# Hybrid decoder block with expert retrieval: tokens of tiles 2 and 3, convolution sums and the sine table read from PSUM, and tile 0 taken ahead of tile 1

### What does this kernel compute?

```python
def conv_module(a, b, dw_w, dw_b, ln_g, ln_b, proj_w):
    h = a * jax.nn.sigmoid(b)
    h = lax.conv_general_dilated(h, dw_w[:, None, :], ...) + dw_b        # 31 taps, 512 channels
    h = jax.nn.silu(layernorm(h, ln_g, ln_b))
    return h @ proj_w

def retention(q, k, v, g, proj_w):          # rotary on q and k, 4 heads, chunks with decay
    ...
    return (o * silu(g)) @ proj_w

def peer(xn, w_q, sub_keys, u_tab, v_tab):  # 8 heads, 128 + 128 keys, 16384 experts, top 16
    q = (xb @ w_q).reshape(PEER_BLOCK, PEER_HEADS, 2, PEER_DKEY // 2)
    s = jnp.einsum("thpd,hpkd->thpk", q, sub_keys)
    s_top, i_top = lax.top_k(s, PEER_TOPK)
    ...
    gate = jax.nn.softmax(c_top, axis=-1)
    u = jnp.take(u_tab, expert, axis=0)
    act = jax.nn.gelu(jnp.einsum("thkd,td->thk", u, xb))
    return jnp.einsum("thk,thkd->td", gate * act, jnp.take(v_tab, expert, axis=0))

def reference(...):
    h = concatenate([meta, x]);  xn = rmsnorm(h);  a, b, q, k, v, g, gate_c, gate_r = split(xn @ w_in)
    merged = sigmoid(gate_c) * conv_module(a, b, ...) + sigmoid(gate_r) * retention(q, k, v, g, ...)
    h = h + merged @ w_out
    h = h + peer(rmsnorm(h), ...)
    return rmsnorm(h)[:, N_META:]
```

### What was edited?

- Dots: for tiles 2 and 3 ScalarE copies the tile's tokens into two PSUM banks (`place_rows`), and the dots read the tokens there and not in SBUF. Those banks are no longer used by the background products; the products of the last scores turn over three banks. The dots of tiles 0 and 1 are as before.
- First pass: the running sums of the 31 taps are kept in the same two PSUM banks (the last tap writes to SBUF); the sine table is copied to the last bank and read there, and the rotation's middle product goes back to the PSUM bank of its head. 60 taps and not 44 are done ahead of the gates. Up to the convolution's end the other products turn over five banks.
- Start: the low part of the meta tokens is taken from PSUM, and the first product (`b`, 0) begins with the high parts alone.
- Order: after `wo` of tile 0 come its normalisation, its transposes (`zT`), and the queries, scores and routing of its first heads; `wo` of tile 1 follows them, and `cp` 1 of tile 1 follows `wo` of tile 0.
- Rings: the regions of `u_ring` and `v_ring` are exchanged; the v ring now lies over the weights of w_out. GpSimd waits for `rp` of tile 1 before the first group, and for the last `wo` of tile 1 before the first v gather.

```diff
...
@@ -68,7 +69,7 @@
-    units = [("xT", 0, 0, "act")] + [("xT", t + 1, i, "dve") for t in FIRST for i in range(2)]
+    units = [("xT", 0, 0, "dve")] + [("xT", t + 1, i, "dve") for t in FIRST for i in range(2)]
     units += [("b", c, 0, "act") for c in range(CT)]
...
@@ -191,12 +194,13 @@
     plan, holder, count, turn = {}, {}, {"act": 0, "dve": 0, "scaled": 0}, 0
+    conv_ends = first_units().index(("var", 0, 0, "act"))
     rest = [step[2:6] for step in background() if step[1] == "unit"]
...
             turn = 0
-        bank = 2 + turn % (BANKS - 3) if beside else turn % (BANKS - 1 if stage in ("zT", "wqA", "sA") else BANKS)
+        bank = 2 + turn % (3 if stage in ("wq", "s") else BANKS - 3) if beside else turn % (FRONT_BANKS if n <= conv_ends else BANKS - 1 if stage in ("zT", "wqA", "sA") else BANKS)
         turn += 1
...
@@ -366,8 +370,8 @@
-        u_ring = at_word(ring0, SLOTS * D).rearrange("p (s d) -> p s d", s=SLOTS)
-        v_ring = at_word(ring0 + SLOTS * D, SLOTS * D).rearrange("p (s d) -> p s d", s=SLOTS)
+        u_ring = at_word(ring0 + SLOTS * D, SLOTS * D).rearrange("p (s d) -> p s d", s=SLOTS)
+        v_ring = at_word(ring0, SLOTS * D).rearrange("p (s d) -> p s d", s=SLOTS)
         turn_at = words["TURN"][0]
@@ -413,7 +417,12 @@
-        banks = [ctx.enter_context(nc.psum_tensor(f"bank{i}", [P, N], f32))[:, :] for i in range(BANKS)]
+        banks = [ctx.enter_context(nc.psum_tensor(f"bank{i}", [P, N], f32))[:, :] for i in range(FRONT_BANKS)]
+        token_rows = ctx.enter_context(nc.psum_tensor("token_rows", [P, 2 * N], f32))[:, :]
+        banks += [token_rows[:, 0:N], token_rows[:, N:2 * N]]
+        banks.append(ctx.enter_context(nc.psum_tensor("bank7", [P, N], f32))[:, :])
+        conv_sum = token_rows.rearrange("p (c t) -> p c t", c=CT)
+        sin_bank = banks[BANKS - 1][:, 0:LA]
         bank_e, bank_w = banks[BANKS - 1][:, 0:TOP], banks[BANKS - 1][:, 2 * TOP:3 * TOP]
...
@@ -609,14 +620,25 @@
-
-                    pe.wait_ge(wlo_ready, p + 1)
                     _, high, low = piece(p)
...
+                        pe.wait_ge(whi_ready, 1)
+                        pe.wait_ge(xhi_ready, 2 * NA + 1)
+                        for k in range(KD):
+                            nc.tensor.matmul(bank[:, 0:b - a], high[:, k, cols], xhi[:, k, a:b], start=k == 0, stop=False)
                         wait_emptied(pe, "xT", NA, 1)
+                        for k in range(KD):
+                            nc.tensor.matmul(bank[:, 0:b - a], high[:, k, cols], xlo[:, k, a:b], start=False, stop=False)
+                        pe.wait_ge(wlo_ready, 1)
+                        for k in range(KD):
+                            last = nc.tensor.matmul(bank[:, 0:b - a], low[:, k, cols], xhi[:, k, a:b], start=False, stop=k == KD - 1)
+                        last.then_inc(unit_done, 1)
+                        continue
+
+                    pe.wait_ge(wlo_ready, p + 1)
                     product(bank[:, 0:b - a], [pair for k in range(KD) for pair in products(
@@ -826,12 +848,11 @@
             pe_unit("mT", 0, 0, 0)
-            both("cp", 1)
+            pe_unit("cp", 0, 1, 0)
             both("wo", 0)
+            pe_unit("cp", 1, 1, 0)
+            pe_unit("zT", 0, 0, 0)
             pe_unit("mT", 1, 0, 0)
-            pe_unit("wo", 0, 1, 0)
-            pe_unit("zT", 0, 0, 0)
-            pe_unit("wo", 1, 1, 0)
@@ -868,11 +889,15 @@
-            for n in range(FRONT_STEPS):
-                if n == 2:
-                    pe_unit("zT", 1, 0, 0)
+            first_queries(0)
+            first_scores(0)
+            both("wo", 1)
+            first_queries(1)
+            first_scores(1)
+            pe_unit("zT", 1, 0, 0)
+            for n in range(2, FRONT_STEPS):
                 first_queries(n)
-                if n > 0:
+                if n > 2:
                     first_scores(n - 1)
@@ -988,7 +1013,6 @@
             A(xhi[:, :, 0:META], bank[:, 0:KD * META].rearrange("p (k t) -> p k t", k=KD), ACT.Copy).then_inc(xhi_ready, 1)
-            A(meta_whole, bank[:, 0:KD * META].rearrange("p (k t) -> p k t", k=KD), ACT.Copy).then_inc(emptied["act"], 1)
             four = lambda b: b[:, :].rearrange("p (k t) -> p k t", k=4)
@@ -1002,6 +1026,8 @@
             high_part(2)
+            act.wait_ge(tables_in, 16 * 9)
+            A(sin_bank, sin_a, ACT.Copy).then_inc(sine_placed, 1)
             for c in range(CT):
@@ -1168,14 +1194,12 @@
-            for t in FIRST:
+            for i in range(2):
+                act_step_beside("unit", "mT", 0, i)
+            act_step_beside("act", "rms", 0, 0)
+            for stage, t in (("zT", 0), ("mT", 1)):
                 for i in range(2):
-                    act_step_beside("unit", "mT", t, i)
-                if t == 1:
-                    act_step_beside("act", "rms", 0, 0)
-            for i in range(2):
-                act_step_beside("unit", "zT", 0, i)
-            act_step_beside("act", "rms", 1, 0)
+                    act_step_beside("unit", stage, t, i)
@@ -1183,7 +1207,9 @@
-                    wait_emptied(act, "zT", 0, 1)
+                    act.wait_ge(h_ssq, 1)
+                if n >= 2:
+
@@ -1196,15 +1222,17 @@
-            for n in range(FRONT_STEPS):
-                if n == 2:
-                    for i in range(2):
-                        act_step_beside("unit", "zT", 1, i)
+            for n in range(2):
                 keep_queries(n)
-                if n > 0:
+                keep_scores(n)
+            softmax(0)
+            act_step_beside("act", "rms", 1, 0)
+            for i in range(2):
+                act_step_beside("unit", "zT", 1, i)
+            for n in range(2, FRONT_STEPS):
+                keep_queries(n)
+                if n > 2:
                     keep_scores(n - 1)
-                if n == 2:
-                    softmax(0)
             keep_scores(FRONT_STEPS - 1)
@@ -1239,12 +1267,23 @@
+            def place_rows(t):
+
+                if t == NA:
+                    for before in plan["before the rows"]:
+                        wait_emptied(act, *before)
+                act.wait_ge(xn2_ready, t + 1)
+                act.wait_ge(u_used, SLOTS + t * PH * TOP)
+                A(token_rows, xn2[:, t, :], ACT.Copy).then_inc(rows_placed, 1)
+
...
             for h in range(GROUPS + 1):
+                if h % PH == 0 and NA <= h // PH < NT:
+                    place_rows(h // PH)
                 if h > 0:
@@ -1293,10 +1332,9 @@
-            wait_emptied(dve, "xT", 0, 0)
-            wait_unit(dve, "xT", NA, 1)
+            bank = wait_unit(dve, "xT", 0, 0)
             dve.wait_ge(xhi_ready, 1)
-            nc.vector.tensor_tensor(xlo[:, :, 0:META], meta_whole, xhi[:, :, 0:META], ALU.subtract)
+            TT(xlo[:, :, 0:META], bank[:, 0:KD * META].rearrange("p (k t) -> p k t", k=KD), xhi[:, :, 0:META], ALU.subtract).then_inc(emptied["dve"], 1)
             for t in FIRST:
@@ -1319,18 +1357,19 @@
                 link(TT(dst, bank[:, 0:width], cosv, ALU.mult))
-                link(TT(tmp[:, n % 2, 0:width], tmp[:, n % 2, 0:width], sinv, ALU.mult))
-                TT(dst, dst, tmp[:, n % 2, 0:width], ALU.add).then_inc(emptied["dve"], 1)
+                link(TT(bank[:, 0:width], tmp[:, n % 2, 0:width], sinv, ALU.mult))
+                TT(dst, dst, bank[:, 0:width], ALU.add).then_inc(emptied["dve"], 1)
                 wait_emptied(dve, stage, h)
...
-            def convolve(step):
+            def convolve(step, sums):
                 for c in range(CT):
-                    step(TS(cv[:, c, :], h_a[:, c, 0:TA], cw[:, c, 0:1], cb[:, c:c + 1], ALU.mult, ALU.add))
+                    step(TS(sums[:, c, :], h_a[:, c, 0:TA], cw[:, c, 0:1], cb[:, c:c + 1], ALU.mult, ALU.add))
                     yield
                     for w in range(1, TAPS):
-                        ins = STT(cv[:, c, :], h_a[:, c, w:w + TA], cw[:, c, w:w + 1], cv[:, c, :], ALU.mult, ALU.add)
+                        to = sums if w < TAPS - 1 else cv
+                        ins = STT(to[:, c, :], h_a[:, c, w:w + TA], cw[:, c, w:w + 1], sums[:, c, :], ALU.mult, ALU.add)
                         if w < TAPS - 1:
@@ -1342,14 +1381,15 @@
             wait_emptied(dve, "a", CT - 1)
-            taps = convolve(link)
+            taps = convolve(link, conv_sum)
+            dve.wait_ge(sine_placed, 1)
             for h in range(HEADS):
-                rotate(h, "q", h, q_a[:, h, :], cos_a[:, META:LA], sin_a[:, META:LA])
+                rotate(h, "q", h, q_a[:, h, :], cos_a[:, META:LA], sin_bank[:, META:LA])
                 some(taps, 4)
             for h in range(HEADS):
-                rotate(HEADS + h, "k", h, k_a[:, h, :], cos_a, sin_a)
+                rotate(HEADS + h, "k", h, k_a[:, h, :], cos_a, sin_bank)
                 some(taps, 4)
-            some(taps, 44)
+            some(taps, 60)
@@ -1485,17 +1525,10 @@
-            for stage, t in (("rp", 0), ("cp", 0), ("rp", 1), ("cp", 1), ("wo", 0)):
```

(55 more changed lines are left out.)

### What did one profiled run look like?

How to read it: one execution, slowest core, us unless ns; L and a number is a source line. 1 busy time by engine, 2 the same in 40 slices (tenths; PEclk the granted TensorE clock), 3 DMA queues, 4 the chain that set the end, 5 groups by cost and what they waited for, 6 DMA issues and landing times.

```text
span 1897.4 us, 16307 instructions
## 1 busy us (share of the span) xinstructions
PE 1124.5 (59%) x4884; PEld 576.3 (30%) x4884; DVE 1281.9 (68%) x2939; ACT 353.6 (19%) x993; POOL 1241.9 (65%) x1053
## 2 busy tenths in 40 slices
PE   6986999686776757866765444555333333333333
PEld 6863755564532322322223222222100010000000
DVE  3898222786898998867665676677776677766451
ACT  5422311121111322211212111211100020000001
POOL 5560400566776777767674777777777777777773
PEclk9995999898888888888887676666656565555667
DMA  7440432899999999999998999999999999999996
GB/s 267 157 154 1 177 134 77 317 373 405 404 391 404 398 375 384 404 406 407 355 395 309 390 393 407 372 389 400 380 384 364 368 393 385 367 373 357 381 398 245
DMA packets 196423, 637.55 MB, mean 336 GB/s; under 512 B 18272, under 2 KB 21216, under 8 KB 196336
## 3 DMA queue, kind: packets, MB, share of 16 engines
q0 software_dynamic: 147456, 536.94, 73.5%
q1 hardware_dynamic: 48880, 99.57, 14.3%
HBM read 634.34 MB, written 2.10 MB: 335 GB/s over the span
## 4 chain that ended last, share of the span: by engine, by line
POOL 40%; PE 19%; issue 14%; DMA 14%; DVE 11%; ACT 2%; SPq 0%; POOLq 0%; DVEq 0%; ACTq 0%
POOL arena L1697 22%; POOL arena L1691 18%; PE bank L592 11%; DMA arena<-in_peer_v,arena 11%; PE bank L910 5%; DVE arena L1333 4%; DMA arena<-in_peer_u,arena 3%; PE bank L640 2%; DVE arena L1595 2%; DVE arena L1323 1%; DMA w_whole<-in_w_in 0%; PE bank L601 0%; ACT arena L1223 0%; ACT arena L963 0%; DVE arena L1376 0%
## 5 line engine op out<-in xcount | busy, mean ns | idle before, releaser
L1595 DVE CUSTOM_DVE_ANT_0 arena<-arena 128x1024 bf16<-128x1024 f32 x512 | 627.3, 1225 | 356.0 <-DMA arena<-in_peer_u,arena 347.8
L910 PE MATMUL bank<-arena 128*32 128x512 f32 x2048 | 403.7, 929 | 646.5 <-DMA arena<-in_peer_v,arena 623.1
L1697 POOL DMA_INDIRECT arena<-in_peer_v,arena x512 | 585.9, 1144 | 246.4 <-issue 147.4
L1691 POOL DMA_INDIRECT arena<-in_peer_u,arena x512 | 544.5, 1064 | 273.3 <-issue 154.9
L592 PE MATMUL bank<-arena 128*128 128x256 f32 (+3 forms) x1544 | 496.6, 478 | 28.6 <-DVE arena L1415 11.3
L592 PEld LDWEIGHTS bank<-arena 128*128 128x128 f32 (+1 forms) x1544 | 293.1, 202 | 255.8 <-issue 211.9
L910 PEld LDWEIGHTS bank<-arena 128*32 128x32 f32 x2048 | 79.6, 144 | 862.3 <-issue 813.1
L1674 POOL TENSOR_TENSOR w_low<-w_whole,w_high 128x2048 fp32r<-128x2048 f32 x24 | 111.2, 4640 | 118.4 <-ACT w_high L986 118.4
L1333 DVE SCALAR_TENSOR_TENSOR arena<-arena 128x256 f32<-128x256 f32 x240 | 153.6, 640 | 9.9
L963 ACT ACTIVATE arena<-bank 128x512 f32<-128x512 f32 (+3 forms) x118 | 57.0, 501 | 407.0 <-PE bank L592 303.4
L1212 ACT ACTIVATE arena<-arena 128x16 f32<-128x16 f32 x32 | 6.9, 216 | 609.6 <-DVEq L1612 609.6
(11 more groups left out here) (142 smaller groups left out, 949.0 us busy)
## 6 DMA issues: line engine op xcount, KB each, us to landing
arena<-in_w_in SPq DMA_DIRECT2D x12, 2048.0 KB, 19.2
w_whole<-in_w_in SPq DMA_DIRECT2D x11, 2048.0 KB, 7.8
arena<-in_peer_wq SPq DMA_DIRECT2D x8, 2048.0 KB, 19.1
arena<-in_ret_proj SPq DMA_DIRECT2D x4, 2048.0 KB, 15.8
arena<-in_w_out SPq DMA_DIRECT2D x4, 2048.0 KB, 17.0
arena<-in_peer_u,arena POOLq DMA_INDIRECT x512, 6.7
arena<-in_peer_v,arena POOLq DMA_INDIRECT x512, 6.7
arena<-in_conv_proj SPq DMA_DIRECT2D x2, 2048.0 KB, 10.9
```

The source lines that it names most:

```text
L910: last = nc.tensor.matmul(y[n][32 * c:32 * c + 32, :], lhs_w[:, k, :], v_ring[:, k % SLOTS, n * N:(n + 1) * N], start=False, stop=False)
L1595: nc.vector.tensor_tensor_reduce(out=junk, in0=u_ring[:, k % SLOTS, :], in1=xn2[:, group // PH, :], scale=1.0, scalar=0.0, op0=ALU.mult, o ...
L1691: nc.gpsimd.indirect_dma_start(u_ring[:, k % SLOTS, :], None, peer_u, bass.IndirectOffsetOnAxis(experts[:, at:at + 1], 0)).then_inc(u_in[k ...
L1697: nc.gpsimd.indirect_dma_start(v_ring[:, k % SLOTS, :], None, peer_v, bass.IndirectOffsetOnAxis(turned_e[:, at:at + 1], 0)).then_inc(v_in[ ...
```

### How long did it take before?

| | before |
|---|---|
| time, median of 3 runs (lowest, highest) | 1897.98 us (1892.87, 1902.37) |
| the profiled execution's own time | 1899.65 us |
| span of its records | 1897.4 us |
| PE / DVE / ACT / POOL busy, share of the span | 59% / 68% / 19% / 65% |
| chain that ended last, by engine | POOL 40%, PE 19%, issue 14%, DMA 14%, DVE 11% |
| first indirect DMA | at 337.5 us |

### What happened to the run time?

Run time went down by 3.2%.

| | before | after |
|---|---|---|
| time, median of 4 runs (lowest, highest) | 1898.29 us (1892.87, 1902.37) | 1837.42 us (1835.02, 1841.15) |
| ratio | | 0.9683, 95% interval 0.9653 to 0.9713 |
| the profiled execution's own time | 1899.65 us | 1836.46 us |
| span of its records | 1897.4 us | 1834.7 us |
| chain that ended last, by engine | POOL 40%, PE 19%, issue 14%, DMA 14%, DVE 11% | PE 27%, DMA 27%, POOL 25%, issue 11%, DVE 7% |

61 us or 3.2% faster; forecast were 1816 us and 82 us of gain.

What follows compares the result with a forecast made beforehand. From about 1150 us GpSimd's own issuing was taken to bound the gathers, with the DMA engines next. 1898 - 50 (dots) - 38 (earlier start) is 1810 us; with leaks 1816 us, range 1788 to 1862.

Steps and rivals of the forecast that it cites:

- 50 us for the dots: Gathers of tiles 2 and 3: dots with tokens in PSUM free GpSimd's issues; 512 x 0.10, about 50 us.
- 38 us for an earlier start: Ahead of the first gather: shorter first pass, tile 0 first and late `cp` sum to 38 us, moving through to the end.
- a few for leaks: Waits of the background work: some gain leaks there, so 1816 us was said where the sum gave 1810.
- the 13 us for taking tile 0 ahead of tile 1: End of the first pass: about 10 us between tile 0's normalisation and routing go, and about 3 us for `cp`.
- The bound: Gathers from about 1150 us: GpSimd limits at 1.40 us each; once freed, DMA engines stop it at 1.28 to 1.30 us.
- the rate of the fastest slices: DMA engines in the trace before: 405 to 410 GB/s at best, 1.28 to 1.30 us for a gather.
- 16.4 us for TensorE's wait: First pass: TensorE's 16.4 us wait for VectorE, stretched under GpSimd's subtractions, goes.
- 4 us for slow clock: First pass: perhaps 4 us of slow clock behind TensorE's wait goes with it.
- 5 us for the first product: Start of the kernel: the first product begins about 5 us sooner.
- the late cp: End of the first pass: removing the late `cp` wins about 3 us.
- The rival of a slower dot with a PSUM operand: Dots of VectorE: 2.4 us each with a PSUM operand, about 1975 us; slower by over 0.5% got 0.05.
- The other, that the PSUM operand frees nothing: GpSimd's issues beside the dots: nothing freed, only the start won, 1860 us; no chance of its own given.

### Why was the prediction right, and where it was off?

The forecast was 1816 us, from 50 us for the dots and 38 us for an earlier start, less a few for leaks. The kernel took 1837.42 us against 1898.29 us, 61 us less: the direction and the main mechanism were right, one term of the sum, the 13 us for taking tile 0 ahead of tile 1, did not arrive, and the largest was somewhat too big.

**The main cause.** A dot that reads both operands from SBUF holds up GpSimd while it writes out an indirect DMA. With the tokens in PSUM the dot takes as long as before (1.221 and 1.225 us), but the issues of tiles 2 and 3 fall from a mean of 1.08 to 0.944 us (in tiles 0 and 1, where the dots were left alone, 1.13 and 1.12 us), and from the first gather of tile 2 to the last the kernel takes 669.9 and not 713.8 us. Given to the kernel before alone, the PSUM tokens made it 1855.16 us against 1894.42 us, ratio 0.9798; taken from the changed kernel alone, with the copies still made, the ratio went from 0.9683 back to 0.988, 37 us (23 to 51), though the trace of that kernel shows 29 us over tiles 2 and 3. Some 60% of the gain (38 of 61 us) is this. Most of the rest is the shorter first pass, told below. This agrees with what the Trainium skill states in "SBUF — State Buffer", section "Who interferes with whom": a VectorE instruction with two SBUF inputs contends with a GpSimd instruction that reads SBUF. The same section tells of a `tensor_tensor` that did not stall a DMA, and infers as the reason that it takes only the read interface while writing descriptors needs the write interface; for these dots and these indirect DMAs the measurement decides otherwise, 73.7 us of stretching in tiles 2 and 3 before and 3.9 us after.

**The size of that term.** 50 us were forecast, 38 us were timed alone and 44 us seen in the traces. The bound was named rightly: once GpSimd is free the DMA engines stop it, at 409 GB/s and a busy share of 1.03 in the window from 1350 us, and it waits for slots. But the rate of the fastest slices (1.28 to 1.30 us for a gather) was taken for a mean over 16 groups; that mean is 669.9 / 510, 1.31 us, against 713.8 / 510, 1.40 us before, and 512 x 0.086 is 44. The two copies into PSUM took 1.03 and 1.01 us, under the 2 to 3 us forecast for each.

**The start, first pass.** VectorE operations with both operands in SBUF had waited out GpSimd's subtractions, eleven of them at 4.6 to 4.8 us each before TensorE's wait ended; with one operand in PSUM none of them did. The forecast put 16.4 us for TensorE's wait, 4 us for slow clock and 5 us for the first product, 25 us. The trace shows the attention stage ended 23.6 us earlier. The first product began 5.4 us sooner (15.96 and 21.39 us) and the wait of 16.38 us is gone, but waits of 1.71 and 4.60 us stand inside the stage, and the slow clock did not go in this trace: the granted clock was 0.50 from 140 to 160 us before and after. Given to the kernel before alone, with the old order, the first pass's part made it 1863.16 us against 1894.42 us, ratio 0.9818, 34 us with an interval from 20 to 49 us, and in its trace the lead of 30.9 us at the end of the attention stage was still 30.2 us at group 2. With the convolution sums and the sine table put back to SBUF in the changed kernel (60 taps still ahead of the gates) the time was 1872.23 us, ratio 0.9901, 41 us lost, and TensorE waited 22.45 us again. This mechanism held, and its lead moves through to the end whole. Its size in the time is wider than in the trace, from 20 to 49 us, and a part of it is the clock of the single execution.

**The start, tile 0 ahead of tile 1.** This is the step that failed. The forecast gave it 13 us (10 for the queries ahead of w_out of tile 1, 3 for the late cp) and argued that any earlier first gather moves the end, since the groups behind it are bound by the DMA engines. In the changed kernel they did not bind it there: from 380 to 420 us, ahead of the third group, they were busy for 0.90 of the time and moved 336 GB/s, against 1.03 and 405 GB/s from 420 to 500 us (0.98 and 368 GB/s before the change). The first gather did come sooner, 299.7 us, where the changed kernel with the old order began at 314.6 us. But that kernel took 1829.67 us, ratio 0.9658 against 0.9683: the new order is worth nothing that the intervals can tell, and in the traces group 2 comes 4 us later with it. The lead is spent in three places, all of which an argument by bytes leaves out. The ring holds eight gathers, and VectorE does not take the first dot before tile 1 is normalised, so GpSimd waits 5.2 us. Tile 1 is normalised 13.8 us later than with the old order, and the queries of both tiles come after it. The weights of the later queries share a slot with those of the first, so their load waits for these queries too, and TensorE stands for 10.2 us until it lands. With the new order the pace of the first groups is set by this chain and no longer by the first gather: put off by 14 us with nothing else changed (GpSimd waiting for the transposes of tile 1), the first gather left no delay in the third group, which began 4.8 us sooner than in the changed kernel with its later dots back in SBUF, whose first groups run the same program without this wait. In all four traces with the new order the third group began 52.0 to 53.7 us after the landing of those later weights, whatever the first gather did. The time of the delayed kernel, 1838.5 us with a ratio of 0.9727 (0.9682 to 0.9772), is too blurred to add to this.

**The sum.** In the traces of before and after: 23.6 us from the first pass, 14.2 us more at the first gather, 21.2 us lost again up to group 2, 5.0 us regained up to group 16, 43.9 us from the dots, 2.8 us lost behind the last u gather; together 62.7 us, the difference of the spans. That the 5.0 us have one cause is not shown. Nor are the smaller pieces (start with the high parts, exchanged rings, three banks for the last scores) measured one by one; the two parts alone give 0.9798 x 0.9818 = 0.962, which is 0.006 under the whole, less than their intervals are wide.

**The chances.** The rival of a slower dot with a PSUM operand (about 1975 us) didn't come: 1.221 us. The other, that the PSUM operand frees nothing (1860 us), didn't either, and its price was too low: with the dots back in SBUF the rest of the change gave a ratio of 0.988, 23 us of gain (10 to 36 by the interval) and not 38, which fits the 13 us of the order that did not arrive.

### What carries over to other kernels?

Where GpSimd issues indirect DMAs one after the other and its busy time and issue gaps fill the window, look at what VectorE runs beside the long ones: if it has two SBUF operands, a copy of the operand that stays the same into free PSUM banks is cheap (here 1.0 us for each of two tiles) and takes the stretch away. An earlier first transfer is worth only what the first full turn of the ring keeps of it; before counting it through to the end, follow the consumer (here the first dot), the other tile that was put back, and the slot that the next weights wait for. When parts of a change are weighed, compare the same event in both traces at several points and not only at the first.

### What did the runs show of the hardware?

- When GpSimd is not held up, the gathers reach a mean of 406 GB/s on this one core (from 1350 to 1750 us), and their time from issue to landing is longer: 9.3 us where it was 6.7 us before (medians of all u gathers). The Trainium skill gives 425 GB/s for a 16 MB load on a single core in "DMA: Bandwidth & Descriptors", section "Bandwidth"; no run here reached it, the fastest 10 us of any trace moved 416 GB/s.
- The granted clock of TensorE behind a stretch in which it waited for VectorE differs between executions of the same instructions: twenty products took 5.95 us in one and 10.98 us in the other, where the granted clock from 140 to 160 us was 0.77 and 0.50 on average. That is 5 us of the lead in a single trace.
